# A hybrid decoder trunk on eight cores: the sample tokens' spatial term as a product by channel on VectorE, and a convolution state that arrives laid out by channel

**Profile.** The page is one execution under the profiler, slowest core; times in us unless marked ns, Lnnn a source line. Parts: engine busy times, 40 slices in busy tenths (PEclk is TensorE's granted clock), DMA queues, the critical chain, the costliest instruction groups (busy, mean ns, idle before and its releaser), DMA issues.

```text
span 2485.2 us, 39325 instructions; the slowest of 8 cores (2482.3 to 2485.2 us)
## 1 busy us (share of the span) xinstructions
PE 2450.5 (99%) x14364; PEld 1312.6 (53%) x14364; DVE 1197.4 (48%) x2103; ACT 763.1 (31%) x1410; POOL 275.9 (11%) x337
## 2 busy tenths in 40 slices
PE   6999999999999999999999999999999999999998
PEld 2666665555444444444456666655554444544443
DVE  3546327444844532733573662373447354146335
ACT  2123235222512222611341333272235122325132
POOL 3011101100011101010010110111001111100000
PEclk9999999999999999999999999999999999999999
DMA  9789536785986635567595883648759675365561
GB/s 143 100 136 173 85 49 82 108 115 80 196 120 77 79 68 76 78 94 95 94 181 86 135 112 61 86 62 108 94 80 185 79 85 68 66 89 69 68 85 68
DMA packets 309968, 243.18 MB, mean 98 GB/s; under 512 B 9058, under 2 KB 292962, under 8 KB 309748
## 3 DMA queue, kind: packets, MB, share of 16 engines
q0 software_dynamic: 288864, 190.26, 58.5%
q1 hardware_dynamic: 20916, 50.41, 6.6%
HBM read 398.75 MB, written 23.60 MB: 170 GB/s over the span
## 4 chain that ended last, share of the span: by engine, by line
PE 96%; DMA 1%; ACT 1%; DVE 1%; issue 1%; POOL 0%; DVEq 0%; ACTq 0%; POOLq 0%
PE ps L524 93%; DMA T<-xT 1%; PE ps L534 1%; PE ps L701 1%; PE ps L558 1%; PE ps L627 1%; PE ps L551 0%; ACT T L873 0%; POOL T L421 0%; DVE R L1393 0%; POOL ring L422 0%; ACT xctm L952 0%; DVE fb L1436 0%; DVE stat L1190 0%; DVE stage L1382 0%
## 5 line engine op out<-in xcount | busy, mean ns | idle before, releaser
L524 PE MATMUL ps<-T,ring 128*128 128x384 bf16 (+2 forms) x7040 | 1285.8, 338 | 4.0 <-DVE B L1450 1.5
L524 PEld LDWEIGHTS ps<-T,ring 128*128 128x128 bf16 x7040 | 682.8, 98 | 534.5 <-issue 7.1
L524 PE MATMUL ps<-ring,B 128*128 128x512 bf16 x2560 | 561.7, 379 | 0.6 <-issue 0.4
L524 PEld LDWEIGHTS ps<-ring,B 128*128 128x128 bf16 x2560 | 248.2, 98 | 295.6 <-issue 6.0
L524 PE MATMUL ps<-B,ring 128*128 128x384 bf16 (+2 forms) x1920 | 370.3, 338 | 0.0
L1404 DVE TENSOR_TENSOR B<-fa,ps 128x512 bf16<-128x512 f32 (+2 forms) x320 | 185.8, 584 | 245.3 <-ACT fa L973 245.0
L973 ACT ACTIVATE fa<-ps 128x512 f32<-128x512 f32 (+2 forms) x320 | 162.9, 513 | 426.5 <-PE ps L524 424.9
L1259 DVE TENSOR_TENSOR fb<-fa,ps 128x384 f32<-128x384 f32 (+1 forms) x160 | 93.5, 584 | 373.5 <-PE ps L524 373.2
L931 ACT ACTIVATE fa<-ps 128x384 f32<-128x384 f32 (+2 forms) x240 | 122.8, 514 | 478.4 <-PE ps L524 356.9
L524 PEld LDWEIGHTS ps<-B,ring 128*128 128x128 bf16 x1920 | 187.9, 98 | 147.2
L524 PE MATMUL ps<-ring,T 128*128 128x512 bf16 x976 | 219.6, 382 | 4.7 <-DMA T<-xT 4.7
(11 more groups left out here) (124 smaller groups left out, 1316.2 us busy)
## 6 DMA issues: line engine op xcount, KB each, us to landing
ring<-w_in POOLq DMA_DIRECT2D x112, 512.0 KB, 10.4
ring<-w_ff POOLq DMA_DIRECT2D x64, 512.0 KB, 14.4
ring<-w_ff POOLq DMA_DIRECT2D x32, 1024.0 KB, 11.5
ring<-w_in POOLq DMA_DIRECT2D x14, 1024.0 KB, 10.3
ring<-w_proj_a POOLq DMA_DIRECT2D x16, 512.0 KB, 16.6
R<-x_p SPq DMA_DIRECT2D x16, 512.0 KB, 7.7
ring<-w_proj_b POOLq DMA_DIRECT2D x16, 512.0 KB, 10.6
ring<-w_pp POOLq DMA_DIRECT2D x16, 512.0 KB, 6.4
```

Of the source, the lines that this page charges most:

```text
L524: ins = engine.matmul(out, a, b, start=m == 0, stop=m == n - 1)
```

**Old kernel.**

- median of 3 runs: 2486.06 us (2486.05 to 2486.52)
- profiled execution, slowest core (core 4): span 2485.2 us
- spans of the eight cores: 2482.3 to 2485.2 us
- PE busy: 2450.5 us, 99%
- DVE, ACT, POOL busy: 48%, 31%, 11%
- chain that ended last: 96% PE
- DMA in the first 62 us / whole span: 143 / 98 GB/s

**Task.**

```python
def chunk_mixer(u, v, lnv_g, lnv_b, w_s, b_s):       # branch A
    vn = layer_norm(v, lnv_g, lnv_b)
    # chunks of 128 positions; 4 groups of channels; pad with zero rows
    ws = jnp.where(tril, w_s, 0.0)                   # (G, 128, 128)
    s = jnp.einsum('gts,bnsgc->bntgc', ws, vc) + b_s.T[None, None, :, :, None]
    return u * s[:, :t], vn

def conv_mixer(bg, cg, xb, buf, conv_w, conv_b):     # branch B
    z = cg * xb
    zp = jnp.concatenate([buf, z], axis=1)           # buf: the last 2 rows (state)
    y = conv_b + sum(conv_w[k] * zp[:, k:k + t] for k in range(3))
    return bg * y, zp[:, -2:]
```

**Modification.**

- The diagonal matmul of the samples and `WsS`, `Bias2s` go. DVE computes the samples' term from `zsf`, `fb = zsf * w_s[g, 0, 0] + b_s[g, 0]`, in one `tensor_scalar` in the place of L1443. It waits for `vn`.
- `zsf` is therefore needed at c = 0: PE turns `xhs` behind the first u product (`t == 1`), and ACT writes `xhs` to `stage` in tile 8's place among the tiles, not `xh`.
- The host hands over the state also by channel (`sconvT`). `conv_load` brings it straight to `zsb`, whose layout becomes [3, 8, 16]. Its transposes, DVE copies, PSUM banks and its place in `stage` go; ACT and DVE wait for the load in the convolution.
- In step 0 the load no longer waits for a row of `stage`; SP issues it right behind the layer's constants.

```diff
@@ PE
-        def conv_state(l):
-            q.wait_ge(*at("conv state", l))
-            transpose_rows(("cst", l), stage[:, stage_row(("cst", l)), :])
...
-            tl = block_tiles(k, w)
+            tl = [i for i in block_tiles(k, w) if i < NT128]
...
-                if i < NT128:
-                    ins = engine.matmul(columns(b, o, 128), xh[:, i, c * 128:(c + 1) * 128], WsT[:, g, :],
-                                        start=True, stop=True)
-                else:
-                    ins = engine.matmul(columns(b, o, SP_), xh[0:SP_, 8, c * 128:(c + 1) * 128], WsS[0:SP_, g, :],
-                                        start=True, stop=True)
+                ins = engine.matmul(columns(b, o, 128), xh[:, i, c * 128:(c + 1) * 128], WsT[:, g, :],
+                                    start=True, stop=True)
...
-                if t == 3 * nw:
-                    if k == 0:
-                        conv_state(0)
-                    if has_samples(k):
-                        q.wait_ge(*at("xhs", k))
-                        transpose_rows(("xhs", k), stage[:, stage_row(("xhs", k)), :], SP_)
+                if t == 1 and has_samples(k):
+                    q.wait_ge(*at("xhs", k))
+                    transpose_rows(("xhs", k), stage[:, stage_row(("xhs", k)), :], SP_)
...
                     transpose_rows(("cro", k), zsf[:, :, :].rearrange("p c t -> p (c t)"))
-                    if next_layer(k):
-                        conv_state(next_layer(k))
@@ ACT
+            if i == NT128:
+                sample_norm(k)
+                return
+            engine.activation(out=xh[:, i, :], in_=bank(key, 0, 1024), func=AF.Identity, bias=sm[:, s, 2:3],
...
             if has_samples(k):
-                sample_norm(k)
                 q.wait_ge(*at("xhs", k))
...
+                        q.wait_ge(*at("conv state", l))
@@ DVE
-            for g in range(4):
-                ins = engine.tensor_scalar(out=WsS[:, g, :], in0=ident[:, 0:SP_], scalar1=ws00[:, g:g + 1],
-                                           scalar2=None, op0=ALU.mult)
...
-                ins = engine.scalar_tensor_tensor(out=Bias2s[:, c:c + 1], in0=ws00[:, g:g + 1],
-                                                  scalar=pv(l, PV_LNVB, c), in1=bs0[:, g:g + 1],
...
-                ins = engine.tensor_copy(out=zsb[:, c, :, 0:2],
-                                         in_=bank(key, c * 128, 2 * SP_).rearrange("p (b k) -> p b k", k=2))
...
-                        engine.scalar_tensor_tensor(out=fb[:, f, m:n], in0=bank(skey, m, n - m),
-                                                    scalar=pv(l, PV_LNVG, c),
-                                                    in1=Bias2s[:, c:c + 1].to_broadcast([128, SP_]),
-                                                    op0=ALU.mult, op1=ALU.add).then_inc(
+                        g = c // 2
+                        q.wait_ge(*at("vn", k))
+                        engine.tensor_scalar(out=fb[:, f, m:n], in0=zsf[:, c, 0:SP_], scalar1=ws00[:, g:g + 1],
+                                             scalar2=bs0[:, g:g + 1], op0=ALU.mult, op1=ALU.add).then_inc(
@@ SP
         def conv_load(l):
-            key = ("cst", l)
-            stage_load(key, stage[0:2 * SP_, stage_row(key), :],
-                       sconv[l, 0:SP_, :, :].rearrange("b k d -> (b k) d"), "conv_state_in", ("conv state", l))
+            engine.dma_start(out=zsb[:, 0:2, :, :], in_=sconvT[l, :, :, :, :]).then_inc(
+                *landed("conv_state_in", ("conv state", l)))
```

More of the change, by code:

```diff
@@ L324, in write_program @@
     zbuf = sb("zbuf", [128, 3, 514])
-    zsb = sb("zsb", [128, 8, SP_, 3])
+    zsb = sb("zsb", [128, 3, 8, SP_])
     xctm = sb("xctm", [128, 4, D], BF16)
@@ L908, in v_norm @@
             q.wait_ge(*at("v scale", k, i))
[L909 to L914, removed]
+            if i == NT128:
+                sample_norm(k)
+                return
+            engine.activation(out=xh[:, i, :], in_=bank(key, 0, 1024), func=AF.Identity, bias=sm[:, s, 2:3],
+                              scale=sm[:, s, 1:2]).then_inc(*up("act_xh", ("xh", k, i), ("taken", key)))
         def sample_norm(k):
@@ L1031, in _ @@
                         q.wait_ge(*at("z sample", k, c))
-                        engine.activation(out=fa[:, s, mm:n], in_=zsb[:, c, :, 0], func=AF.Identity,
+                        q.wait_ge(*at("conv state", l))
+                        engine.activation(out=fa[:, s, mm:n], in_=zsb[:, 0, c, :], func=AF.Identity,
                                           bias=pv(l, PV_CB, c), scale=pv(l, PV_CW0, c)).then_inc(
@@ L1211, in masks @@
             q.wait_ge(*at("masked", l))
-            engine.tensor_copy(out=WsT[:, :, :], in_=st)
-            for g in range(4):
-                ins = engine.tensor_scalar(out=WsS[:, g, :], in0=ident[:, 0:SP_], scalar1=ws00[:, g:g + 1],
-                                           scalar2=None, op0=ALU.mult)
-            ins.then_inc(*up("dve_layer", ("spatial weights", l)))
+            engine.tensor_copy(out=WsT[:, :, :], in_=st).then_inc(*up("dve_layer", ("spatial weights", l)))
         def layer_sums(l):
@@ L1224, in layer_sums @@
                 g = c // 2
-                engine.scalar_tensor_tensor(out=Bias2[:, c, :], in0=bank(key, g * 128, 128), scalar=pv(l, PV_LNVB, c),
-                                            in1=bs3[:, g, :], op0=ALU.mult, op1=ALU.add)
-                ins = engine.scalar_tensor_tensor(out=Bias2s[:, c:c + 1], in0=ws00[:, g:g + 1],
-                                                  scalar=pv(l, PV_LNVB, c), in1=bs0[:, g:g + 1],
+                ins = engine.scalar_tensor_tensor(out=Bias2[:, c, :], in0=bank(key, g * 128, 128),
+                                                  scalar=pv(l, PV_LNVB, c), in1=bs3[:, g, :],
                                                   op0=ALU.mult, op1=ALU.add)
@@ L1231, in layer_sums @@
                              ("stage free", ("lcb", l))))
-        def conv_state(l):
-            key = ("cst", l)
-            q.wait_ge(*at("transposed", key))
-            for c in range(8):
-                ins = engine.tensor_copy(out=zsb[:, c, :, 0:2],
-                                         in_=bank(key, c * 128, 2 * SP_).rearrange("p (b k) -> p b k", k=2))
-            ins.then_inc(*up("dve_layer", ("taken", key), ("stage free", key)))
         def f_row(key):
@@ L1315, in conv_block @@
             if m < n:
-                engine.tensor_tensor(out=zsb[:, c, :, 2], in0=fa[:, s, m:n], in1=bank(xkey, m, n - m),
+                engine.tensor_tensor(out=zsb[:, 2, c, :], in0=fa[:, s, m:n], in1=bank(xkey, m, n - m),
                                      op=ALU.mult).then_inc(*up("dve_z", ("z sample", k, c), ("taken", xkey)))
                 q.wait_ge(*at("z sample", k, c))
-                engine.tensor_copy(out=zsf[:, c, 0:SP_], in_=zsb[:, c, :, 2]).then_inc(
+                engine.tensor_copy(out=zsf[:, c, 0:SP_], in_=zsb[:, 2, c, :]).then_inc(
                     *up("dve_z", *([("conv rows", k)] if c == 7 else [])))
@@ L1328, in conv_block @@
             if m < n:
+                q.wait_ge(*at("conv state", l))
                 for tap in (1, 2):
                     q.wait_ge(*at(("tap sample", "conv sample 1")[tap - 1], k, c))
-                    engine.scalar_tensor_tensor(out=fa[:, s, m:n], in0=zsb[:, c, :, tap],
+                    engine.scalar_tensor_tensor(out=fa[:, s, m:n], in0=zsb[:, tap, c, :],
                                                 scalar=pv(l, PV_CW0 + tap, c), in1=fa[:, s, m:n],
@@ L1426, in _ @@
             for c in range(8):
-                if k == 0 and c == 3:
-                    conv_state(0)
                 for w in range(nw):
@@ L1440, in _ @@
                                                 op0=ALU.mult, op1=ALU.add).then_inc(
[L1441 removed]
+                        *up("dve_spatial", ("taken", skey), *([("spatial", k, c, w)] if m == n else [])))
                     if m < n:
[L1443 to L1447 removed]
+                        g = c // 2
+                        q.wait_ge(*at("vn", k))
+                        engine.tensor_scalar(out=fb[:, f, m:n], in0=zsf[:, c, 0:SP_], scalar1=ws00[:, g:g + 1],
+                                             scalar2=bs0[:, g:g + 1], op0=ALU.mult, op1=ALU.add).then_inc(
+                            *up("dve_spatial", ("spatial", k, c, w)))
                     q.wait_ge(*at("spatial", k, c, w))
```

15 lines of the change are left out of this document (4 added, 11 removed).

**Effect.** About level: a run takes 0.24% less time than it did.

The changed kernel takes 2480.46 us (median of 11 runs, 2479.75 to 2481.57), the kernel before 2486.53 us (median of 12 runs, 2485.48 to 2487.20). The ratio is 0.9976, with a 95% interval of 0.9967 to 0.9984: 0.24% faster, or between 0.16% and 0.33%. The forecast was 2480.4.

A forecast was written before the change was run, and what follows sets the result against it. PE was taken to bound the kernel (last chain 96% PE), through its stream time and few waits. Gains 4.7 (step 0), 0.65 (step 2), 0.87 (step 1), less 0.5 (early load), make 5.7 us: 2480.4 us, range 2478.6 to 2484.0.

The forecast's parts named there:

- A in step 0, 0.70 us later: Step 0's u loop: product u(c=1, w=1), landmark A, waits for ACT's eight `zsf` writes and starts 0.70 us later.
- The other reading, 1.74: Step 0: if DVE's saving doesn't reach ACT, product u(1,1) starts 1.74 us later.
- A to B in step 0, 28.4 us: Step 0, product u(1,1) to first gate product: 28.4 instead of 33.74 us, from transposes, bank waits and sample matmuls.
- rival 2: U loop of step 0: the two bank waits of 2.4 us return; gain 3.3, time 2482.8 us; chance 0.12.
- Seven sample matmuls at 0.20 us: Each u loop behind u(1,1): each removed 16-column matmul takes up 0.20 us of PE's stream, 1.40 us in all.
- Rival 1: U loops: a sample matmul is worth only its columns; gain 3.0, time 2483.1 us; chance 0.08.
- DVE keeps pace: Step 0's channel blocks: DVE's idle time waiting for PE falls from 0.34 to 0.14 us per block.
- Step 2, 0.65 us: U loop of step 2: u(1,1) 1.34 us later, transposes 0.59 and seven sample matmuls 1.40 given back; 0.65 us gained.
- Step 1, 0.87 us: Pool stage of step 1: the state's transposes leave PE with nothing waiting behind them; 0.87 us gained.
- The early load, 0.5 us lost: Step 0's start: the state's load, issued some 23 us earlier, takes DMA time from x and delays it; 0.5 us lost.
- rival 3: First 40 us: a later x lengthens the low-clock stretch behind its wait; gain 3.1, time 2483.0 us; chance 0.12.
- rival 4: 55 to 62 us: PE's waits grow to 2.1 us, the clock falls to 1.2 GHz; 2486.5 to 2488 us; chance 0.04.

The follow-up runs named there:

- experiment 5: Changed kernel with two of ACT's eight `zsf` writes moved ahead of tile 7's norm, the other six behind it; median 2479.93 us.
- Experiment 1: Kernel before with only the state loaded by channel, its transposes and copies gone; sample matmul stays on PE; median 2482.62 us.
- either half alone: Kernel before with only the state by channel, 2482.62 us; or changed kernel with the state by rows and transposed again, 2483.22 us.
- experiment 4: Kernel before with the sample matmul over all 128 rows, zeros beyond the samples, instead of 16; median 2484.07 us.
- Experiment 3: Changed kernel with the state's load in step 0 held back to where it was issued before; median 2480.09 us.
- experiment 8: Changed kernel with two more 128 KB loads into an unread buffer right behind the state's load; median 2480.50 us.

**Why the prediction was right, and where it was wrong.**

**A in step 0, 0.70 us later: right.** 0.69. It rested on two things. DVE's saving reaches ACT: tile 7's norm moved ahead by 1.05 us relative to u, and 1.04 was forecast. And ACT's eight writes, not the norm, hold the bank, which experiment 5 confirms from the other side. The other reading, 1.74, did not come about.

**A to B in step 0, 28.4 us: right.** 28.33. Experiment 1 shows that both bank waits went with the second pair. They did not come back, as rival 2 had it, apart from the `cvs` wait that had been there (0.50, before 0.51). The prediction has PE wait for DVE to empty the oldest bank; the rows show that DVE was itself idle for 2.52 us, waiting for PE, and that the wait is the time of one block on DVE. But the shares of the two halves can't be told from this sum: either half alone removes most of the waits.

**Seven sample matmuls at 0.20 us: right, and for a reason that the prediction didn't give.** The steps of 3.98 us are as forecast. Rival 1, "a sample matmul is worth only its columns", is refuted for this matmul, but experiment 4 shows that it is the 16 rows that cost, not the matmul as such. The Trainium skill (TensorE: Matmul & The Clock Gate, section Back-to-back issue gap) gives a floor of about 25 ns for a matmul of few columns; the 0.03 us of the full-height one agrees, and the 0.20 us of the one over 16 rows doesn't.

**DVE keeps pace: right.** DVE's timeline, changed kernel; L1411 is the new product, L1402 the first step of the next block:

```profile
66.09 0.29 DVE L1411 TENSOR_SCALAR fb<-zsf,ws_sb,bs_sb 128x16 f32<-128x16 f32 x1
...
67.15 0.62 DVE L1402 SCALAR_TENSOR_TENSOR fb<-ps,pvec_sb,Bias 128x384 f32<-128x384 f32 x1 [0.16 <-PE ps L617]
```

0.14 us of idle time per block was forecast, and 0.16 is left where it was 0.34. DVE still waits for PE, not PE for DVE.

**Step 2, 0.65 us: right, a little too small.** A2 is 1.38 us later (1.34 forecast), and A2 to B2 28.33 us (28.5). 0.75 was gained; the prediction counted the work of the transposes in step 2, 0.59, but not a pause of 0.09 us ahead of them and one of 0.08 behind them that went too.

**Step 1, 0.87 us: right.** 0.88 on the typical core, and 0.88 in experiment 1 too.

**The early load, 0.5 us lost: wrong.** The step that failed is "What it takes from them delays x", which was mis-sized. Experiment 3 measures 0.10 us (0.07) for it, and experiment 8 0.17 (0.05) for each further load. The prediction took the load's share of the engines, 0.56 us, as time added to x. But the shares are no parts of a whole: the DMA share in the earlier trace rows is 1.45, and in the 8 us of the earlier trace rows the other queue had 86.9% beside SP's 34.8%, 121.7% together. So a share taken by one queue need not be time taken from another. The wait for x did grow, 4.92 us in this profile against 4.72. But when x lands differs among the cores by over 2 us (the first product behind the wait starts at 30.03 to 32.11 us in the changed kernel), so one wait of one core can't carry that term. The Trainium skill (DMA: Bandwidth & Descriptors, section Queues, rings and completion order) has each engine take turns between the queues. From that the prediction concluded that the full cost counts; the runs don't show that cost. Whether the load's packets found gaps, or delayed transfers that nobody waited for, wasn't tried.

**Rivals 3 and 4, the clock: not so.** For rival 3 the stretch behind the wait for x would have to be longer. From the first product behind the wait to the next group of matmuls (L601, now L596) it took 9.54 us on core 4 before and 9.13 on core 0 after, and 8.99 and 8.69 in the mean of the eight cores. Single cores lie between 8.4 and 9.6, so one execution doesn't show that it became shorter, but it gives no sign of 2.6 us more. For rival 4, the windows near 60 us (granted clock, DMA share and GB/s at the end as in the earlier trace rows, ahead of them the busy time of PE, PEld, DVE, ACT and POOL, each with its number of instructions):

```profile
56.00:58.00 2.00, 1.72 (x15) 1.07 (x13) 1.30 (x6) 1.07 (x2) 1.39 (x2) 1.00 1.19 119
58.00:60.00 2.00, 0.78 (x8) 0.49 (x7) 1.24 (x3) 1.96 (x5) 0.00 (x0) 1.00 1.18 136
60.00:62.00 2.00, 1.69 (x13) 0.98 (x11) 1.70 (x4) 1.30 (x6) 0.00 (x0) 1.00 1.37 172
```

PE was busy for only 0.78 of the 2 us from 58 to 60, with a wait of 1.22 us in it, and the granted clock stayed at 1.00, the level of 2.4 GHz. The waits ahead of A come to 0.28 + 1.22 + 0.31 = 1.81 us, less than the 2.1 of rival 4.

**The total: closer than its parts, and that is luck.** The forecast of 2480.4 is 0.1 us off because two misses cancel. The gain was put at 5.7 us, and the median times gave 2486.53 - 2480.46 = 6.07. And the base, 2486.06 from three runs, is 0.47 below the median of twelve. Of the gain, the stretches from u to B2 were forecast at 6.2 and gave 6.3, the difference being step 2; the 0.5 us to be lost lay ahead of u and isn't there. The gain of the slowest core is 0.3 us smaller than that of the mean core, since the slowest stands 1.58 us above the mean after the change and 1.24 before (1.35 in experiment 3, 1.59 in experiment 1). Whether that difference is more than chance stays open. The measured 0.24% lies on the far side of 0.2%, as forecast, but its interval begins at 0.16%.

**What to carry to other kernels.**

When a matmul over a few rows stands between full ones, try it first over all rows with zeros: here that gave as much as moving the product to another engine, without the waits that the move brought in. Two groups that each take a pair of banks, one right behind the other, cost waits of 2.37 us on top of 1.5 us of work. Removing or moving either helps, but the two gains don't add. Where the last pair became two single banks with a hand-over each, no wait was left. A bank's release is as late as the last instruction queued ahead of it on the engine that frees it, and short pieces of that work can go into gaps the engine has anyway.

**What the runs showed of the hardware that I had not expected.**

- A matmul of 16 columns between full tiles takes up 0.20 us of PE's stream over 16 rows, and 0.03 us over 128 rows (experiment 4).
- 128 KB more between 24 and 33 us, with two queues at 121.7% of the engines together, delays the whole by 0.1 to 0.2 us (experiments 3 and 8), where its share of the engines would make 0.56.
- DVE's product of 128x16 values from SBUF with two scalars per partition takes 0.28 us; the instruction that it replaces, which read PSUM, took 0.22 to 0.23 us. Reading SBUF in place of PSUM didn't make it faster; the two instructions differ in form as well, so what the source alone does isn't shown.
